# First norm and loads of a hybrid S5 encoder layer reordered, and the first two weight blocks of u applied in two halves

## The diff under test

Group 0 of the first two weight blocks is split: both are applied to tiles 0 and 1 first (128x256 each), then to tiles 2 and 3. GpSimd requests the weights once tile 2 has landed instead of the first half of tile 3. SyncE holds the loads of tiles 4, 5 and 7 until weight blocks 1, 3 and 6 have landed, and the load of `lam` moves up. The first eight transposed pieces are spread over six PSUM banks instead of two. The order of the steps of the norm is written out for ScalarE and VectorE: the copies of tile 3 now precede the norm of tile 4. The turns of the three engines are changed to match.

```diff
--- before.py
+++ after.py
@@ -40,7 +40,14 @@
 XIN_OF = [0, 1, 2, 3, 0, 1, 2, 0, 1]
 XS_OF = [(0, 1, 4, 5)[i % 4] for i in range(9)]
 
+NORM_ACT = (("rows", 0), ("rows", 1), ("copy", 0), ("rows", 2), ("row", 3), ("row", 3), ("copy", 1), ("rows", 3), ("copy", 2), ("copy", 3),
+            ("rows", 4), ("copy", 4), ("rows", 5), ("rows", 6), ("copy", 5), ("rows", 7), ("copy", 7), ("rows", 8), ("copy", 8))
+NORM_DVE = (("rows", 0), ("rows", 1), ("copy", 0), ("rows", 2), ("row", 3), ("copy", 1), ("rows", 3), ("copy", 2), ("copy", 3),
+            ("rows", 4), ("copy", 4), ("rows", 5), ("copy", 5), ("rows", 6), ("rows", 7), ("copy", 6), ("copy", 7), ("rows", 8), ("copy", 8))
+
 UGROUPS = ((3, 0, 4), (5, 4, 2), (8, 6, 2))
+
+LOAD_AFTER = {4: 1, 5: 3, 7: 6}
 
 NFAR, SLOTS = 4, 6
 
@@ -243,6 +250,11 @@
     return [(i, h) for i, (kind, _) in enumerate(TILES) for h in range(1 if kind == "edge" else 2)]
 
 
+def piece_bank(c):
+
+    return (6, 7, 4, 5, 0, 1)[c % 6] if c < 8 else 6 + c % 2
+
+
 def taken(k, i, h):
 
     s = k.sig("vN") if h or TILES[i][0] == "edge" else k.sig("aN")
@@ -265,11 +277,11 @@
         yield
     order = pieces()
     for c, (i, h) in enumerate(order):
-        pb = k.ps[6 + c % 2]
+        pb = k.ps[piece_bank(c)]
         xs = k.xs[XS_OF[i]]
         e.wait_ge(vN.sem, vN.of("xs", i, h))
-        if c >= 2:
-            e.wait_ge(*taken(k, *order[c - 2]))
+        if c >= 6:
+            e.wait_ge(*taken(k, *order[max(n for n in range(c) if piece_bank(n) == piece_bank(c))]))
         if TILES[i][0] == "edge":
             pv = pb[:, 0:256].bitcast(BF16)
             for q in range(16):
@@ -318,14 +330,18 @@
         e.wait_ge(pN.sem, pN.of("gain", w))
         e.copy(out=k.gpre[:, 512 * w:512 * w + 512], in_=k.ps[w][:]).then_inc(aN.up("gpre", w), 1)
         yield
-    yield from act_norm_rows(k, 0)
-    for i, (kind, t) in enumerate(TILES):
-        if i + 1 < len(TILES):
-            yield from act_norm_rows(k, i + 1)
-        if kind == "edge":
+    rows = [act_norm_rows(k, i) for i in range(len(TILES))]
+    for what, i in NORM_ACT:
+        if what == "rows":
+            yield from rows[i]
             continue
+        if what == "row":
+            next(rows[i])
+            yield
+            continue
+        t = TILES[i][1]
         e.wait_ge(pN.sem, pN.of("tr", i, 0))
-        src = k.ps[6 + pieces().index((i, 0)) % 2][:].bitcast(BF16).rearrange("p (a b) -> p a b", a=8)
+        src = k.ps[piece_bank(pieces().index((i, 0)))][:].bitcast(BF16).rearrange("p (a b) -> p a b", a=8)
         e.copy(out=k.hT[:, 0:8, 128 * t:128 * t + 128], in_=src).then_inc(aN.up("ev", i, 0), 1)
         yield
 
@@ -378,13 +394,19 @@
         e.tensor_copy(out=k.gpre[:, 512 * w:512 * w + 512], in_=k.ps[w][:]).then_inc(vN.up("gpre", w), 1)
         yield
     e.wait_ge(vN.sem, vN.of("gpre", 3))
-    yield from dve_norm_rows(k, 0)
-    for i, (kind, t) in enumerate(TILES):
-        if i + 1 < len(TILES):
-            yield from dve_norm_rows(k, i + 1)
+    rows = [dve_norm_rows(k, i) for i in range(len(TILES))]
+    for what, i in NORM_DVE:
+        if what == "rows":
+            yield from rows[i]
+            continue
+        if what == "row":
+            next(rows[i])
+            yield
+            continue
+        kind, t = TILES[i]
         if kind == "edge":
             e.wait_ge(pN.sem, pN.of("tr", i, 0))
-            pv = k.ps[6 + pieces().index((i, 0)) % 2][:, 0:256].bitcast(BF16)
+            pv = k.ps[piece_bank(pieces().index((i, 0)))][:, 0:256].bitcast(BF16)
             e.tensor_copy(out=k.hTe[:], in_=pv.rearrange("p (a b) -> p a b", a=16)).then_inc(vN.up("ev", i, 0), 1)
             yield
             e.wait_ge(vN.sem, vN.of("ev", i, 0))
@@ -392,7 +414,7 @@
             yield
             continue
         e.wait_ge(pN.sem, pN.of("tr", i, 1))
-        src = k.ps[6 + pieces().index((i, 1)) % 2][:].bitcast(BF16).rearrange("p (a b) -> p a b", a=8)
+        src = k.ps[piece_bank(pieces().index((i, 1)))][:].bitcast(BF16).rearrange("p (a b) -> p a b", a=8)
         e.tensor_copy(out=k.hT[:, 8:16, 128 * t:128 * t + 128], in_=src).then_inc(vN.up("ev", i, 1), 1)
         yield
 
@@ -517,6 +539,15 @@
         pb = k.ps[2 + n % U_BANKS]
         if n >= U_BANKS:
             e.wait_ge(*u_taken(k, n - U_BANKS))
+        if n == 0:
+
+            for h in range(2):
+                e.wait_ge(aN.sem, aN.of("ev", 1, 0))
+                e.wait_ge(vN.sem, vN.of("ev", 1, 1))
+                e.wait_ge(k.sig("d_wus%d" % h).sem, k.sig("d_wus%d" % h).of(h))
+                for q in range(16):
+                    e.matmul(k.ps[2 + h][:, 0:256], lhsT=k.wus[:, h, q, :], rhs=k.hT[:, q, 0:256], start=q == 0, stop=q == 15)
+                yield
         if g == "edge":
             e.wait_ge(vN.sem, vN.of("ev", 6, 0))
             for mm in range(8):
@@ -531,8 +562,9 @@
                 e.wait_ge(vN.sem, vN.of("ev", i, 1))
             if g == 0:
                 e.wait_ge(k.sig("d_wus%d" % m).sem, k.sig("d_wus%d" % m).of(m))
+            j1 = 2 if n < 2 else 0
             for q in range(16):
-                ins = e.matmul(pb[:, 0:128 * nj], lhsT=k.wus[:, m, q, :], rhs=k.hT[:, q, 128 * j0:128 * (j0 + nj)], start=q == 0, stop=q == 15)
+                ins = e.matmul(pb[:, 128 * j1:128 * nj], lhsT=k.wus[:, m, q, :], rhs=k.hT[:, q, 128 * (j0 + j1):128 * (j0 + nj)], start=q == 0, stop=q == 15)
         else:
             f = int(g[3:])
             for q in range(16):
@@ -1726,6 +1758,9 @@
         if i >= 4:
             before = max(j for j in range(i) if XIN_OF[j] == XIN_OF[i])
             e.wait_ge(vN.sem, vN.of("xs", before, 1))
+        if i in LOAD_AFTER:
+            m = LOAD_AFTER[i]
+            e.wait_ge(k.sig("d_wus%d" % m).sem, k.sig("d_wus%d" % m).of(m))
         if kind == "edge":
             e.dma_start(out=xb[0:16, :], in_=k.xseq[0:16, :]).then_inc(d.landing("meta"), 16)
             e.dma_start(out=xb[16:32, :], in_=k.xseq[NROW - 16:NROW, :]).then_inc(d.landing(i), 16)
@@ -1738,8 +1773,9 @@
                 e.dma_start(out=k.g16[:], in_=k.g16_d).then_inc(k.sig("d_g16").landing(0), 16)
             else:
                 e.dma_start(out=xb[:], in_=k.xseq[r0:r0 + 128, :]).then_inc(d.landing(i), 16)
+        if i == 4:
+            e.dma_start(out=k.lam[:], in_=k.lam_d).then_inc(k.sig("d_lam").landing(0), 16)
         if i == 7:
-            e.dma_start(out=k.lam[:], in_=k.lam_d).then_inc(k.sig("d_lam").landing(0), 16)
             e.dma_start(out=k.vecs[:], in_=k.vecs_d).then_inc(k.sig("d_vecs").landing(0), 16)
             e.dma_start(out=k.kpos[:], in_=k.cf_d).then_inc(k.sig("d_kpos").landing(0), 16)
             for b in range(2):
@@ -1955,7 +1991,7 @@
 
 def pool_w(k):
     e = k.nc.gpsimd
-    e.wait_ge(k.sig("d_xin3").sem, k.sig("d_xin3").of(3))
+    e.wait_ge(k.sig("d_xin2").sem, k.sig("d_xin2").of(2))
     for m in range(8):
         e.dma_start(out=flat(k.wus[:, m, :, :]), in_=k.w_in[m]).then_inc(k.sig("d_wus%d" % m).landing(m), 16)
         yield
@@ -2119,20 +2155,20 @@
 TURNS = {
     "pe":
-        "N14 U1 N2 U5 N1 U2 N1 U1 N1 U2 N1 U1 N1 U4 Q1 U13 Q1 U10 ...
+        "N10 U1 N2 U4 N2 U4 N2 U1 N1 U3 N2 U2 N2 U3 Q1 U13 Q1 U10 ...
     "act":
-        "N21 U3 N1 U1 N2 U2 N1 P1 N1 U1 N1 U1 N2 U2 Q2 N1 U2 Q2 U1 X1 ...
+        "N18 U2 N1 P1 U1 N2 U2 N2 U2 N1 N2 U2 N2 U2 N1 Q1 U1 N1 Q2 U1 Q1 X1 ...
     "dve":
-        "Q1 N25 P2 N3 P1 N1 Q1 N1 Q1 N2 Q2 N1 Q5 U1 ...
+        "Q1 N20 P2 N5 P1 N7 Q1 N1 Q8 U1 ...
```

## What the kernel has to compute

```python
D_MODEL, BATCH, SEQ, N_META, S5_WIDTH, FFN_HIDDEN = 2048, 4, 2048, 16, 1024, 5632
h = rms_norm(h_stream, g_mix_pre[l])                 # x * rsqrt(mean(x*x) + 1e-6) * g
proj = h @ w_in[l]                                   # (B, L, 8192)
u_s, x_c, b_c, c_c, gl_s, gl_c = jnp.split(proj, splits, axis=-1)
y_s = s5_bidirectional(u_s, ...)                     # needs u of all tokens
y_s = jax.nn.gelu(y_s)
y_s = y_s * jax.nn.sigmoid(y_s @ w_glu[l] + b_glu[l])
y_s = y_s @ w_s_up[l]
y_c = (b_c * centred_dwconv3(c_c * x_c, ...)) @ w_c_up[l]
merged = jax.nn.sigmoid(gl_s + gb_s) * y_s + jax.nn.sigmoid(gl_c + gb_c) * y_c
h_stream = h_stream + rms_norm(merged @ w_o[l], g_mix_post[l])
# then the feed-forward part: norm, silu(gate) * up, w_ffn_out, norm, residual
```

## Baseline

| | before |
|---|---|
| time, median of 3 runs | 1789.36 us (lowest 1788.87) |
| profiled execution: time / span of its slowest core | 1789.13 / 1788.1 us |
| spans of the 8 cores | 1784.5 to 1788.1 us |
| granted TensorE clock, mean of a core | 0.998 to 0.999 |
| busy: TensorE, VectorE, ScalarE, GpSimd | 98%, 39%, 29%, 7% |
| VectorE, busy tenths in 40 slices of the span | 4576888988887324428410101010010100101023 |
| TensorE, the same | 5999999999999999999999999999999999999998 |

### One profiled run, no edit

How to read it: one execution, slowest core, us unless ns; L and a number is a source line. 1 busy time by engine, 2 the same in 40 slices (tenths; PEclk the granted TensorE clock), 3 DMA queues, 4 the chain that set the end, 5 groups by cost and what they waited for, 6 DMA issues and landing times.

```text
span 1788.1 us, 26810 instructions; the slowest of 8 cores (1784.5 to 1788.1 us)
## 1 busy us (share of the span) xinstructions
PE 1748.3 (98%) x10024; PEld 866.9 (48%) x10024; DVE 697.5 (39%) x870; ACT 515.3 (29%) x971; POOL 119.6 (7%) x262
## 2 busy tenths in 40 slices
PE   5999999999999999999999999999999999999998
PEld 3687655544444444444444444444444444444443
DVE  4576888988887324428410101010010100101023
ACT  4783665655656320015300000000000000101010
POOL 1000000000000011100000000000000000000000
PEclk9999999999999999999999999999999999999999
DMA  9638444366777759948934446465565423434467
GB/s 234 187 129 161 68 88 81 64 135 122 138 133 152 158 102 195 231 81 240 238 61 83 75 71 108 84 109 88 88 110 86 71 36 74 85 65 82 81 143 237
DMA packets 88382, 213.41 MB, mean 119 GB/s; under 512 B 34432, under 2 KB 35072, under 8 KB 84000
## 3 DMA queue, kind: packets, MB, share of 16 engines
q0 software_dynamic: 31744, 121.71, 41.3%
q1 hardware_dynamic: 52192, 82.73, 15.9%
q10 hardware_dynamic: 4320, 7.24, 1.1%
HBM read 299.67 MB, written 33.62 MB: 186 GB/s over the span
## 4 chain that ended last, share of the span: by engine, by line
PE 91%; DMA 3%; ACT 2%; issue 1%; DVE 1%; POOL 0%; SPq 0%; ACTq 0%; DVEq 0%; POOLq 0%
PE ps L1599 34%; PE ps L1129 21%; PE ps L1606 16%; PE ps L1431 6%; PE ps L1332 3%; PE ps L541 3%; PE ps L535 2%; DMA wus<-w_in 2%; PE ps L1326 2%; PE ps L1298 1%; PE ps L941 1%; DMA xin<-xseq 1%; DMA wfo<-w_ffn_out 1%; PE ps L850 0%; PE ps L1552 0%
## 5 line engine op out<-in xcount | busy, mean ns | idle before, releaser
L1599 PE MATMUL ps<-hN,wf 128*128 128x512 bf16 x2816 | 608.1, 379 | 0.0
L1599 PEld LDWEIGHTS ps<-hN,wf 128*128 128x128 bf16 x2816 | 274.9, 98 | 332.3
L1129 PE MATMUL ps<-hT,wr 128*128 128x512 bf16 (+1 forms) x1920 | 375.9, 351 | 0.0
L1606 PE MATMUL ps<-wfo,agr 128*128 128x512 bf16 x1408 | 304.2, 379 | 0.3 <-DMA wfo<-w_ffn_out 0.3
L1682 DVE TENSOR_TENSOR agr<-ps,sgt 128x512 bf16<-128x512 f32 x88 | 60.7, 691 | 536.7 <-PE ps L1599 530.4
L1129 PEld LDWEIGHTS ps<-hT,wr 128*128 128x128 bf16 x1920 | 179.9, 97 | 167.5 <-issue 0.4
L1606 PEld LDWEIGHTS ps<-wfo,agr 128*128 128x128 bf16 x1408 | 137.5, 98 | 166.8 <-issue 0.7
L1649 ACT ACTIVATE sgt<-ps 128x512 f32<-128x512 f32 x88 | 52.3, 597 | 536.3 <-PE ps L1599 536.3
L1431 PE MATMUL ps<-wo,mgd 128*128 128x512 bf16 x512 | 111.6, 379 | 0.6 <-DVE mgd L1400 0.6
L1691 DVE TENSOR_TENSOR facc<-ps,gp2a 128x512 f32<-128x512 f32 x24 | 16.6, 692 | 212.2 <-ACT sqj L1658 212.2
L1658 ACT ACTIVATE sqj<-ps 128x512 bf16<-128x512 f32 x32 | 19.1, 596 | 267.0 <-PE ps L1606 267.0
(11 more groups left out here) (213 smaller groups left out, 1361.9 us busy)
## 6 DMA issues: line engine op xcount, KB each, us to landing
wf<-w_ffn_in POOLq DMA_DIRECT2D x88, 512.0 KB, 6.0
wr<-w_in POOLq DMA_DIRECT2D x52, 512.0 KB, 7.0
wfo<-w_ffn_out POOLq DMA_DIRECT2D x16, 1408.0 KB, 12.4
xb<-xT SPq DMA_DIRECT2D x16, 512.0 KB, 4.4
yc_d<-keep SPq DMA_DIRECT2D x32, 256.0 KB, 4.5
yr<-yc_d SPq DMA_DIRECT2D x32, 256.0 KB, 12.6
wo<-w_o POOLq DMA_DIRECT2D x16, 512.0 KB, 16.8
xr<-xseq SPq DMA_DIRECT2D x16, 512.0 KB, 9.7
```

The lines of the kernel that those rows point to most:

```text
L1129: ins = e.matmul(d_bank(k, name)[:, 0:hi - lo], lhsT=w[:, q, :], rhs=src[:, q, lo:hi], start=q == 0, stop=q == nk - 1)
L1599: ins = e.matmul(k.ps[n % 6][:], lhsT=w[:, q, :], rhs=k.hN[:, q, 512 * blk:512 * blk + 512], start=q == 0, stop=q == 15)
L1606: ins = e.matmul(k.ps[t][:], lhsT=k.agr[:, 11 * kc + q, 128 * t:128 * t + 128], rhs=k.wfo[kc][:, q, :], start=kc == 0 and q == 0, stop=kc ...
```

## Expected

The prediction took TensorE, busy 98% of the span, to bound the kernel, with the change acting on its idle first 31 us. It summed 5.5 - 1 = 4.5 us gained, to 1784.8 us, range 1780 to 1789.5.

## On the chip

Run time went up by 0.96%.

The changed kernel is slower. The median of all 23 runs is 1819.43 us against 1790.05 us for the kernel before. The ratio, which leaves out the executions that were slow on a whole die, is 1.0096, 95% interval [1.0072, 1.0119].

A forecast was written before the change was run, and what follows sets the result against it.

The forecast's parts named there:

- That the weights would come earlier and TensorE start earlier: First 31 us: weights requested about 2 us earlier, block 0 at 23 and block 1 at 26 us, third block 7 us earlier.
- That the lead would be 5 to 6 us once tiles 4 and 5 were transposed: TensorE after the third block: tiles 4 and 5 still to transpose, under 1.9 us each, leaving 5 to 6 us.
- That the full DMA engines would cost 1 to 2 us through tile 8: Loads up to tile 8: same bytes, landing near 61 us as before, so the earlier TensorE waits 1 to 2 us.
- That most of the lead would survive into the far tokens: Far tokens' sums of squares: they follow, ScalarE is relieved by earlier evictions, so most of the lead survives.
- The strongest way to the other side: Tile 7 waits for block 6, far loads released some 4 us later, TensorE waits for sums: 1793 us; no separate chance given.
- That VectorE would take another microsecond in the scan: Scan stage: VectorE, at 80 to 90% there, may take another microsecond.

## Afterwards

### Why the prediction was wrong

Forecast was a gain of 4.5 us, to 1784.8 us (1780 to 1789.5). Measured was a loss. The median of 23 runs is 1819.43 us against 1790.05, and these runs of the changed kernel fall in two main groups: one near 1797 us, about 7.5 us over the kernel before, and one of 8 runs near 1820 us, in which one or two pairs of cores had a mean granted clock near 0.98. The cause of the second group stays open; ten more runs of the same kernel, in a second series, had none of it. The loss that all runs share, 1797 us against 1789.8, is outside the range and on the other side, and its main cause is shown: TensorE stood still for 8.39 us on the slowest core, because the load of tile 4 was held back and TensorE's fixed order asked for that tile.

- **That the weights would come earlier and TensorE start earlier: right.** The forecast put the first two blocks at 23 and 26 us and the third block's start 7 us earlier than its 41 us. The first half block started at 25.54 us on the slowest core (at 24.31 us on the mean of the eight), and block 1 had landed at 29.05 us, 3 us later than forecast. The third block started at 34.8 us (31.34 us and two half blocks of 1.75 us), 6 us earlier than before.
- **That the lead would be 5 to 6 us once tiles 4 and 5 were transposed: the step that failed.** It charged tile 4 with under 1.9 us of transposing and nothing for coming. The load of tile 4 is held until block 1 has landed, so it was requested at 29.05 us instead of 14.56, took 12.5 us beside six weight blocks that were already queued, and had then to be squared (1.91 us) and scaled (2.35 us). TensorE, which must transpose it before it may start the fourth block, stood still for 8.39 us on the slowest core and 7.3 us on the mean of the eight. **This is the main cause of the loss that all runs share.** With the load of tile 4 alone released again, the last sum of squares came 5.2 us earlier, of the 8.65 us by which the changed kernel is late there. With the load still held but two weight blocks put ahead of the transposes of tile 4, the wait fell to 2.10 us or less and the same 5.2 us came back. With the holds alone put into the kernel before, TensorE idled 18.47 us and the profiled execution took 1808.68 us.
- **The clock, which the forecast left out.** After the 8.39 us of idling the granted clock was 0.50 (1.2 GHz) for the next 5.5 us, and four blocks took 15.89 us instead of 13.98: 1.9 us on top of the wait. The Trainium skill ("TensorE: Matmul & The Clock Gate", Part 1: The HAM clock gate) says that the idle array falls back to half its clock and that renewed work lifts it again; the trace agrees, with 1.00 ahead of the stall, 0.50 behind it and 0.98 after that. After 2.68 us of idling for tile 8 the clock fell once more (0.63 over 4 us) and three half-width blocks (48 matmuls of 128x256) took 7.08 us against 5.40 us at full clock. These 1.7 us were hidden, though, as far as other runs show. With the load of tile 4 alone released, two cores took 7.07 and 6.64 us for these blocks and then waited 0.27 and 0.33 us for the first sum of squares of the far tokens; the other six took 5.40 or 5.41 us and then waited 1.94 to 2.04 us. All eight needed 21.3 to 21.4 us from the eighth block to that sum.
- **That the full DMA engines would cost 1 to 2 us through tile 8: the right place, too small, and for another reason.** The sum took off only 1 us for it. TensorE waited 2.68 us for tile 8. With no load held at all that wait was still 2.71 us, and with the load of tile 4 released and the norm of tile 8 moved back ahead of the copies of tile 7 it was gone. So it was not the landing of the tile but the new order on ScalarE and VectorE. Moving that norm back made the stretch on TensorE from the eighth block to the first sum 2.9 us shorter. The forecast had put no price on the new order.
- **That most of the lead would survive into the far tokens: wrong.** The changed kernel lost its lead in the stall. Without the stall little of it survives either. With no load held, the first product came 3.3 us earlier than in the kernel before (27.60 against 30.86 us on the mean of the cores), and the eighth block ended at the same time (62.23 against 62.26 us): some 2.3 us are the transposes of tiles 3 and 4, which now come after the first product, and TensorE waits for weight blocks, 0 to 3.6 us by core. With tile 4 alone released a lead of 1.6 us was left at that point, and the 4.7 us behind it used it up.
- **The strongest way to the other side was 1793 us, through tile 7: half of the loss, and the wrong tile.** It spoke of tile 7 behind block 6 and of far loads released some 4 us late. They were requested 17 us late (68.66 against 51.51 us), and TensorE waited for the first sum (0.34 us on this core, 2.0 us once the stall ahead of it was gone), but that is the smaller part. The wait that counted was the first of the three holds.
- **That VectorE would take another microsecond in the scan: not seen.** The changed kernel is 8.65 us late at the last sum and 7.9 us at the end, on the mean of the cores.

On the slowest cores the parts add up. From the first product to the last sum of squares the kernel before takes 128.77 - 31.06 = 97.7 us and the changed one 138.94 - 25.54 = 113.4 us, 15.7 us more. Of these 9.1 are waits (8.39 + 2.68 + 0.34 + 1.30 = 12.7 against 0.76 + 0.48 + 1.04 + 1.29 = 3.6 us), 3.6 the lower clock after them, and 2.6 the transposes of tiles 3 and 4, which now fall inside the stretch (near 0.9 and 1.7 us); the remaining 0.4 us is made of smaller differences. The start is 5.5 us earlier, so the last sum is 10.2 us later, and the spans of the two cores differ by 8.3 us.

Means of the eight cores, in us, of one execution each, show where each edit acts:

| kernel | first product | eighth block ends | from there to first sum | last sum |
|---|---|---|---|---|
| before | 30.86 | 62.26 | 16.67 | 127.73 |
| changed | 24.31 | 66.11 | 21.44 | 136.38 |
| changed, no load held | 27.60 | 62.23 | 21.36 | 132.70 |
| changed, tile 4 not held | 26.86 | 60.68 | 21.32 | 131.22 |
| the same, and norm of tile 8 put back | 27.16 | 62.22 | 18.43 | 129.82 |

The hold of tile 4 acts ahead of the end of the eighth block (5.4 us between the second and the fourth line), the order of the norm behind it (2.9 us).

Not settled: about 2 us are left at the last sum when tile 4 is released and the norm order is mended. They lie behind the eighth block, which ends when it did before; there TensorE waits 1.94 to 2.04 us for the first sum. The far loads are requested at 62.71 us in that kernel, when the edge tile has been scaled, against 51.51 us before, and the norms of tiles 5 and 7 are later too (the scaling of tile 7 ends at 66.4 us against 64.0 before), but no run isolates any of these.

### What to carry to other kernels

On engines that run in a fixed order, a load may be delayed only until the first instruction in that order that needs it, less the time that the load takes beside what is already queued (12.5 us here) and less the work between landing and use (5.3 us here, from 41.57 to 46.84 us). When the DMA engines are full, putting one operand first takes the time from the other, so look at which work can run on the data that comes first, and place that work, not only the load: two blocks moved ahead of one transpose were worth as much as the early load. And charge a stall of TensorE with its clock, but only where TensorE is what the work behind it waits for: here the 8.39 us stall cost 1.9 us more, while the 1.7 us of slower blocks after the wait for tile 8 only shortened the next wait.

### What the runs showed of the hardware

- A 1 MB tile requested behind eight weight blocks of 512 KB on another queue took 12.5 us to land with the DMA share at 0.99 to 1.05, so the two queues shared the engines: the tile landed at 41.57 us, in the midst of the blocks, of which block 1 landed at 29.05 us and block 6 at 52.91 us (the times at which the held loads of tiles 4 and 7 were requested). The Trainium skill ("DMA: Bandwidth & Descriptors", Queues, rings and completion order) says that each DMA engine takes turns between the queues that have work, packet by packet; the trace agrees with that as far as these landings show.
- The same wait does not always cost the clock. After 2.68 us of waiting for tile 8 the granted clock read 0.63 over the next 4 us in the changed kernel, and three half-width blocks took 7.08 us; after 2.69 us at the same place in the kernel with tile 4 released it read 1.00, and the same blocks took 5.40 us. In one and the same execution of that kernel, two cores took 7.07 and 6.64 us for these blocks after a wait of 2.68 us, and the other six 5.40 or 5.41 us.
- In one execution of the changed kernel six cores read a granted clock of 0.81 from 100 to 200 us while two cores of the same chip read 1.00; one of the six was at 0.81 from 34 us and back at 1.00 only after 260 us. Nothing here shows what sets it off.
